# The last LayerNorm of tiles 0 to 3 split over ScalarE, VectorE and GpSimd in a two-layer diffusion trunk

## The chip, the core and the metric

The kernel is one program on one core of a Trainium2 chip. Five engines run side by side, each through its own list of instructions: TensorE (PE in the profile), VectorE (DVE), ScalarE (ACT), GpSimd (POOL) and SyncE (SP), which here only issues DMAs. They meet through semaphores. The metric is the device time of one execution in microseconds (us); lower is better.

## What is computed

Two trunk layers run over 640 tokens of width 1024 (128 context tokens, 512 latent tokens). Each layer ends with a mixture of experts, two experts to a token, and a LayerNorm over its result. The change concerns this last LayerNorm of the second layer, whose result is the kernel's output:

```python
def layer_norm(x, g, b):
    xf = x.astype(F32)
    mu = jnp.mean(xf, axis=-1, keepdims=True)
    xc = xf - mu
    var = jnp.mean(xc * xc, axis=-1, keepdims=True)
    return (xc * lax.rsqrt(var + LN_EPS) * g.astype(F32) + b.astype(F32)).astype(x.dtype)
...
    y2 = hier_moe(h2, ...)
    x = layer_norm(alpha * x + gt_m * y2, lp["ln2_g"], lp["ln2_b"])
```

## The kernel before

The 640 tokens are five row tiles (T = 5) of 128 partitions by 1024 columns of f32; x3[:, t, :] is tile t, and it lies in the tensor xr. The order of the work is written out by hand: each engine has its own block of code for each stage, and semaphores tie them together. The last stage is `finish`. When it starts, xr holds the scaled residual, and the two expert rows of each token lie in DRAM (rows). GpSimd gathers them at the end of the second layer's block (line 1092): two indirect DMAs for each tile, ten in all, into pieces of mg and store.

In `finish`, the work on one tile is this.

- Adding the expert rows (`rows_added`). For tiles 0 and 1, VectorE adds the first gathered row itself (line 775) and the second in line 833. For tiles 2 to 4, TensorE adds the two gathered rows into PSUM with matmuls against the identity (`experts_summed`, line 756; 26 rows for warming stand before them at line 651), and VectorE adds that sum in line 833. Line 833 also leaves the sum along the row, which line 840 turns into minus the mean (mean_ready).
- Variance. ScalarE takes the squares of x minus the mean with their sum (line 822), then the root of it (line 823, std2_ready).
- Normalising. VectorE takes the reciprocal of the root (line 845), then (x - mean) times the row of scales (line 846; bcA[:, 2, :] is ln2_g, spread over the partitions, and lies in the tensor ar), then times the reciprocal plus the row of biases (line 847; bcA[:, 3, :] is ln2_b), and signals x2_done.
- Storing. SP waits for x2_done of tile t and stores the tile, 512 KB (line 809). When all five stores have landed, the program ends.

VectorE's list takes the tiles with one step of lag: sum and mean of tile t, then the normalising of tile t - 1. The small columns of the statistics lie in st. `step(...)` makes an engine wait for its own instruction.

GpSimd's list has nothing in `finish`: its last rows are the ten gathers and a wait of the second layer's block.

Of the kernel before, what the change touches and what calls it, by code (L numbers as in the profile page):

```python
# [8 lines left out]
ALU, ACT, AXL = mybir.AluOpType, mybir.ActivationFunctionType, mybir.AxisListType  # L9
# [5 lines left out]
T = 5  # L15
# [339 lines left out]
def build_program(nc, A):  # L355

    with ExitStack() as ctx:
        def sb(name, width, dt=F32, parts=P):
            return ctx.enter_context(nc.sbuf_tensor(name, [parts, width], dt))
# [21 lines left out]
        st = sb("st", 64)  # L381
# [12 lines left out]
        x3 = xr[:, :].rearrange("p (t d) -> p t d", t=T)  # L394
# [47 lines left out]
        bcA = ar[:, 0:4096].rearrange("p (v d) -> p v d", v=4)  # L442
# [301 lines left out]
        def experts_summed(pe, was, on, t):  # L744

            ps = on.wait_slot(pe, ("sum", t))
            if t == 2:
                pe.wait_ge(was.experts_done, 1)
                kept_running(ps, 50)
                pe.wait_ge(was.first_in[1], 16 * 3)  # L750
                kept_running(ps, 26)
            pe.wait_ge(was.yg_in[t - 1], 16 * 2)
            for h in range(2):
                cols = slice(512 * h, 512 * (h + 1))
                for w in range(2):
                    last = nc.tensor.matmul(ps[:, cols], ident, yg[t][w][:, cols], start=w == 0, stop=w == 1, skip_group_check=True)
            last.then_inc(on.filled, 1)
# [9 lines left out]
        def rows_added(dve, step, was, on, t):  # L767

            x = x3[:, t, :]
            if t == 0:  # L770
                dve.wait_ge(was.ln_rows, 16 * 4)
                dve.wait_ge(was.x1_done, T)
            if t < 2:
                dve.wait_ge(*((was.yg_in[0], 16 * 2) if t else (was.first_in[0], 16 * 3)))
                step(nc.vector.tensor_tensor(x, x, yg[t][0], ALU.add))
                if t == 0:
                    dve.wait_ge(was.first_in[1], 16 * 3)
                return yg[t][1]
            return on.wait_filled(dve, ("sum", t))
# [21 lines left out]
        def finish(block, was, on):  # L801

            squares = br[:, 5120:5120 + D]

            @block.sync
            def _(sp):
                for t in range(T):
                    sp.wait_ge(on.x2_done, t + 1)
                    sp.dma_start(y_out[P * t:P * (t + 1), :], x3[:, t, :]).then_inc(on.out_stored, 16)
                sp.wait_ge(on.out_stored, 16 * T)  # L810

            @block.tensor
            def _(pe):
                for t in range(2, T):
                    experts_summed(pe, was, on, t)

            @block.scalar
            def _(act):
                step = Steps(act, act_step, act_steps)
                for t in range(T):  # L820
                    act.wait_ge(on.mean_ready, t + 1)
                    step(nc.scalar.activation(squares, x3[:, t, :], ACT.Square, bias=st[:, 56 + t:57 + t], accum_out=st[:, 12 + t:13 + t]))
                    nc.scalar.activation(st[:, 40 + t:41 + t], st[:, 12 + t:13 + t], ACT.Sqrt, scale=1.0 / D, bias=eps).then_inc(on.std2_ready, 1)

            @block.vector
            def _(dve):
                step = Steps(dve, dve_step, dve_steps)
                V = nc.vector
                for t in range(T + 1):
                    if t < T:  # L830
                        x = x3[:, t, :]
                        out = rows_added(dve, step, was, on, t)
                        last = V.tensor_tensor_reduce(out=x, in0=x, in1=out, scale=1.0, scalar=0.0, op0=ALU.add, op1=ALU.add,
                                                      accum_out=st[:, 24 + t:25 + t])
                        if t < 2:
                            step(last)
                        else:
                            last.then_inc(on.dve_moved, 1)
                            on.wait_moved(dve, ("sum", t))
                        V.tensor_scalar(st[:, 56 + t:57 + t], st[:, 24 + t:25 + t], -1.0 / D, None, ALU.mult).then_inc(on.mean_ready, 1)  # L840
                    if t:
                        x = x3[:, t - 1, :]
                        dve.wait_ge(on.mean_ready, t)
                        dve.wait_ge(on.std2_ready, t)
                        V.reciprocal(st[:, 49 + t:50 + t], st[:, 39 + t:40 + t])
                        step(V.scalar_tensor_tensor(out=x, in0=x, scalar=st[:, 55 + t:56 + t], in1=bcA[:, 2, :], op0=ALU.add, op1=ALU.mult))
                        V.scalar_tensor_tensor(out=x, in0=x, scalar=st[:, 49 + t:50 + t], in1=bcA[:, 3, :], op0=ALU.mult, op1=ALU.add)\
                            .then_inc(on.x2_done, 1)

        def layer(block, l, was, on):  # L850

# [1781 lines left out]
        with nc.Block() as block:  # L2633
            start(block)
            for l in range(DEPTH):
                layer(block, l, stages[l - 1] if l else None, stages[l])
            finish(block, stages[DEPTH - 1], stages[DEPTH])
# [24 lines left out]
```

## Time and profile before

| | us |
|---|---|
| median of 3 runs | 2034.86 (2032.9 to 2035.55) |
| the profiled execution's own time | 2031.18 |
| its span, on which all rows below stand | 2029.1 |
| VectorE's first instruction in `finish` starts | 1999.48 |
| VectorE's last instruction ends | 2026.03 |
| from there to the span's end | 3.07 |

The span is the profiled part of an execution; its own time has 2.08 us around it. The rows of the profile give an instruction's start, its duration and what it waited for. Times in the text are microseconds from the start of the span, so that the last stage runs from about 1999 to 2029.

### The profile page before, as it was taken

How to read it: one execution, taken by the hardware profiler on the slowest of the kernel's cores; microseconds unless marked ns; L12 is line 12 of the kernel's file. 1: busy time of each engine (PE TensorE's matmuls, PEld its weight loads, DVE VectorE, ACT ScalarE, POOL GpSimd, SP SyncE). 2: the span in 40 equal slices, each digit the busy share in tenths (PEclk: the TensorE clock that was granted, in tenths of full speed). 3: DMA queues.
4: the chain of work that ended last, by engine and by line, in shares of the span. 5: the costliest groups of instructions: out<-in, count | busy, mean ns of one | idle time of the engine just before them, and what ended most of it. 6: DMA issues, size and time to landing. Idle time of an engine off the chain costs nothing.

```text
span 2029.1 us, 25598 instructions
## 1 busy us (share of the span) xinstructions
PE 1936.8 (95%) x10181; PEld 1283.9 (63%) x10181; DVE 962.5 (47%) x1822; ACT 477.7 (24%) x877; POOL 138.8 (7%) x195
## 2 busy tenths in 40 slices
PE   6999999999999998999899999999999999989996
PEld 3787776667766785433467777756677677743333
DVE  2255235544444577433373553354444446673335
ACT  1342124333331001000043422242334210100001
POOL 2000000000010003000030010000000100030002
PEclk8999999999999998999999999999999999999998
DMA  9692112423245517999672212133332422479985
GB/s 364 228 324 65 50 52 75 144 99 110 91 148 178 186 57 261 349 369 344 253 232 93 63 55 63 32 112 110 117 104 84 166 73 104 146 288 344 357 334 190
DMA packets 138567, 345.58 MB, mean 170 GB/s; under 512 B 10368, under 2 KB 82608, under 8 KB 128784
## 3 DMA queue, kind: packets, MB, share of 16 engines
q1 hardware_dynamic: 110992, 248.98, 35.6%
q0 software_dynamic: 20832, 72.23, 9.9%
q10 hardware_dynamic: 6624, 22.70, 2.7%
q8 instruction: 85, 1.39, 0.3%
q14 instruction: 34, 0.28, 0.0%
HBM read 286.40 MB, written 60.10 MB: 171 GB/s over the span
## 4 chain that ended last, share of the span: by engine, by line
PE 82%; DVE 7%; DMA 6%; ACT 2%; issue 1%; POOL 0%; SPq 0%; POOLq 0%; DVEq 0%; ACTq 0%
PE PS L1100 77%; PE PS L1104 4%; DMA store<-in_expert_w_up_dram 3%; DMA ar<-in_ada_w_dram 1%; DVE ar L1923 1%; DMA mg<-rows_h,whole 1%; ACT ar L1660 1%; DVE xr L1923 1%; ACT store L1660 0%; DVE mg L1923 0%; ACT xr L1660 0%; DVE ar L2145 0%; DVE st L1929 0%; DMA mg<-rows,whole 0%; DVE ar L2143 0%
## 5 line engine op out<-in xcount | busy, mean ns | idle before, releaser
L1100 PE MATMUL PS<-store 128*128 128x320 f32 (+2 forms) x3360 | 882.6, 422 | 11.9 <-ACT ar L1660 3.9
L1100 PEld LDWEIGHTS PS<-store 128*128 128x128 f32 (+1 forms) x3360 | 622.5, 188 | 246.8 <-issue 29.6
L1100 PE MATMUL PS<-store,mg 128*64 (+2 forms) x2152 | 499.7, 534 | 14.0 <-DVE mg L2540 5.3
L1100 PEld LDWEIGHTS PS<-store,mg 128*64 128x64 f32 (+1 forms) x2152 | 232.1, 155 | 227.6 <-issue 203.6
L1660 ACT ACTIVATE xr<-PS 128x320 f32<-128x320 f32 (+1 forms) x156 | 63.7, 414 | 419.7 <-PE PS L1100 419.6
L1923 DVE TENSOR_TENSOR store<-store 128x512 f32<-128x512 f32 (+1 forms) x168 | 118.3, 727 | 80.0 <-PE PS L1100 76.2
L1923 DVE TENSOR_TENSOR xr<-PS,xr 128x320 f32<-128x320 f32 x96 | 44.7, 487 | 179.2 <-ACT xr L1660 161.8
L1660 ACT ACTIVATE mg<-PS 128x256 f32<-128x256 f32 x66 | 25.3, 384 | 399.9 <-PE PS L1100 258.7
L1660 ACT ACTIVATE ar<-PS 128x640 f32<-128x640 f32 (+5 forms) x114 | 57.8, 543 | 233.8 <-PE PS L1104 170.9
L1923 DVE TENSOR_TENSOR mg<-PS,mg 128x256 f32<-128x256 f32 x33 | 14.0, 424 | 188.9 <-ACT mg L1660 188.9
L1660 ACT ACT_TABLE_LOAD x78 | 100.1, 1283 | 1.4
L1100 PE MATMUL PS<-ar,store 64*128 64x256 f32 (+2 forms) x480 | 79.3, 386 | 2.1 <-DVE xr L1923 0.9
L1104 PEld LDWEIGHTS PS<-const,mg 128*128 128x128 f32 x386 | 41.5, 141 | 53.8 <-issue 52.3
L1923 DVE TENSOR_TENSOR store<-PS,store 128x320 f32<-128x320 f32 x48 | 22.3, 486 | 104.0 <-ACT store L1660 95.2
L1100 PE MATMUL PS<-xr,store 128*128 128x320 f32 x256 | 71.5, 432 | 0.0
L1100 PEld LDWEIGHTS PS<-ar,store 64*128 64x128 f32 (+1 forms) x480 | 55.3, 187 | 21.0 <-issue 5.7
L1923 DVE TENSOR_TENSOR ar<-PS,ar 128x256 f32<-128x256 f32 (+1 forms) x86 | 36.7, 428 | 67.1 <-PE PS L1100 38.2
L651 PE MATMUL PS<-const 128*128 128x128 f32 x370 | 56.5, 324 | 9.0 <-ACTq L1909 8.5
L1660 ACT ACTIVATE ar<-ar,sm 128x513 f32<-128x513 f32 (+2 forms) x80 | 55.9, 699 | 31.3 <-DVE sm L2276 31.0
L1660 ACT ACTIVATE store<-PS 128x320 f32<-128x320 f32 (+1 forms) x68 | 31.8, 480 | 128.1 <-PE PS L1100 123.2
L1100 PEld LDWEIGHTS PS<-xr,store 128*128 128x128 f32 x256 | 48.6, 190 | 20.3
L651 PEld LDWEIGHTS PS<-const 128*128 128x128 f32 x370 | 54.3, 173 | 11.2 <-ACTq L1909 10.2
(265 smaller groups left out, 1705.4 us busy)
## 6 DMA issues: line engine op xcount, KB each, us to landing
store<-in_w_in_dram SPq DMA_DIRECT2D x50, 1024.0 KB, 6.2
store<-in_ada_w_dram SPq DMA_DIRECT2D x43, 1024.0 KB, 5.4
store<-in_expert_w_gate_dram SPq DMA_DIRECT2D x33, 1024.0 KB, 8.4
store<-in_expert_w_up_dram SPq DMA_DIRECT2D x33, 1024.0 KB, 10.7
store<-in_expert_w_down_dram SPq DMA_DIRECT2D x33, 1024.0 KB, 5.6
rows<-const POOLq DMA_DIRECT2D x2, 8960.0 KB, 35.7
rows<-ar ACTq DMA_DIRECT2D x33, 512.0 KB, 8.9
mg<-rows SPq DMA_DIRECT2D x27, 512.0 KB, 12.4
```

The costliest lines, as they stand in the source:

```text
L651: nc.tensor.transpose(ps[:, 0:P], ident, ident)
L1100: return nc.tensor.matmul(out, lhsT, rhs, start=start, stop=stop, skip_group_check=True)
L1104: return nc.tensor.transpose(out, in_, ident[0:n, 0:n])
L1660: return nc.scalar.activation(out, in_, func, **kw)
L1923: return V.tensor_tensor(out, a, b, op)
```

## The change

The old lines 845 to 847 stay as they are for tile 4 alone; its end is now signalled with a semaphore of the layer before that is no longer in use at this point (was.var2_ready), since x2_done is counted up by GpSimd. For tiles 0 to 3 the work is divided:

- VectorE takes the reciprocal and multiplies minus the mean with it, a column of one number for each row (rs_ready).
- ScalarE takes x times the reciprocal plus that column (x_norm). It stands in ScalarE's list behind the squares and root of the next tile.
- VectorE multiplies with the row of scales (x1_done). In its list this stands behind sum, mean and reciprocal two tiles later.
- GpSimd adds the row of biases (x2_done).
- SP stores tiles 0 to 3 on x2_done and tile 4 on VectorE's signal.

```diff
--- before.py
+++ after.py
@@ -805,7 +805,10 @@
             @block.sync
             def _(sp):
                 for t in range(T):
-                    sp.wait_ge(on.x2_done, t + 1)
+                    if t < T - 1:
+                        sp.wait_ge(on.x2_done, t + 1)
+                    else:
+                        sp.wait_ge(was.var2_ready, T + 1)
                     sp.dma_start(y_out[P * t:P * (t + 1), :], x3[:, t, :]).then_inc(on.out_stored, 16)
                 sp.wait_ge(on.out_stored, 16 * T)
 
@@ -821,6 +824,17 @@
                     act.wait_ge(on.mean_ready, t + 1)
                     step(nc.scalar.activation(squares, x3[:, t, :], ACT.Square, bias=st[:, 56 + t:57 + t], accum_out=st[:, 12 + t:13 + t]))
                     nc.scalar.activation(st[:, 40 + t:41 + t], st[:, 12 + t:13 + t], ACT.Sqrt, scale=1.0 / D, bias=eps).then_inc(on.std2_ready, 1)
+                    if t:
+                        act.wait_ge(was.rs_ready, T + t)
+                        nc.scalar.activation(x3[:, t - 1, :], x3[:, t - 1, :], ACT.Identity, scale=st[:, 49 + t:50 + t], bias=st[:, 59 + t:60 + t])\
+                            .then_inc(was.x_norm, 1)
+
+            @block.gpsimd
+            def _(pool):
+                pool.wait_ge(was.ln_rows, 16 * 4)
+                for t in range(T - 1):
+                    pool.wait_ge(was.x1_done, T + t + 1)
+                    nc.gpsimd.tensor_tensor(x3[:, t, :], x3[:, t, :], bcA[:, 3, :], ALU.add).then_inc(on.x2_done, 1)
 
             @block.vector
             def _(dve):
@@ -839,13 +853,19 @@
                             on.wait_moved(dve, ("sum", t))
                         V.tensor_scalar(st[:, 56 + t:57 + t], st[:, 24 + t:25 + t], -1.0 / D, None, ALU.mult).then_inc(on.mean_ready, 1)
                     if t:
-                        x = x3[:, t - 1, :]
                         dve.wait_ge(on.mean_ready, t)
                         dve.wait_ge(on.std2_ready, t)
-                        V.reciprocal(st[:, 49 + t:50 + t], st[:, 39 + t:40 + t])
-                        step(V.scalar_tensor_tensor(out=x, in0=x, scalar=st[:, 55 + t:56 + t], in1=bcA[:, 2, :], op0=ALU.add, op1=ALU.mult))
-                        V.scalar_tensor_tensor(out=x, in0=x, scalar=st[:, 49 + t:50 + t], in1=bcA[:, 3, :], op0=ALU.mult, op1=ALU.add)\
-                            .then_inc(on.x2_done, 1)
+                        step(V.reciprocal(st[:, 49 + t:50 + t], st[:, 39 + t:40 + t]))
+                    if 1 <= t < T:
+                        V.tensor_tensor(st[:, 59 + t:60 + t], st[:, 55 + t:56 + t], st[:, 49 + t:50 + t], ALU.mult).then_inc(was.rs_ready, 1)
+                    if t >= 2:
+                        x = x3[:, t - 2, :]
+                        dve.wait_ge(was.x_norm, T + t - 1)
+                        V.tensor_tensor(x, x, bcA[:, 2, :], ALU.mult).then_inc(was.x1_done, 1)
+                x = x3[:, T - 1, :]
+                step(V.scalar_tensor_tensor(out=x, in0=x, scalar=st[:, 55 + T:56 + T], in1=bcA[:, 2, :], op0=ALU.add, op1=ALU.mult))
+                V.scalar_tensor_tensor(out=x, in0=x, scalar=st[:, 49 + T:50 + T], in1=bcA[:, 3, :], op0=ALU.mult, op1=ALU.add)\
+                    .then_inc(was.var2_ready, 1)
 
         def layer(block, l, was, on):
```

The end of VectorE's list shows what stands around the last tiles; xr is the tile, ar holds the rows of scales and biases, st the statistics, PS is PSUM. Line 833 is the sum. Before, from the sum of tile 4 on:

```order
L833 ISA xr,st<-xr,PS 128x1024 [waits filled_2]
L833 ISA st 128x1
L840 TENSOR_SCALAR st<-st 128x1 [waits dve_moved_2]
L845 RECIPROCAL st<-st 128x1 [waits std2_ready_2,mean_ready_2]
L846 SCALAR_TENSOR_TENSOR xr<-xr,st,ar 128x1024
L847 SCALAR_TENSOR_TENSOR xr<-xr,st,ar 128x1024 [waits dve_step]
L845 RECIPROCAL st<-st 128x1 [waits std2_ready_2,mean_ready_2]
L846 SCALAR_TENSOR_TENSOR xr<-xr,st,ar 128x1024
L847 SCALAR_TENSOR_TENSOR xr<-xr,st,ar 128x1024 [waits dve_step]
```

After, from the sum of tile 4 on (the first three rows are sum, its accumulator, and mean):

```order
L847 ISA xr,st<-xr,PS 128x1024 [waits filled_2]
L847 ISA st 128x1
L854 TENSOR_SCALAR st<-st 128x1 [waits dve_moved_2]
L858 RECIPROCAL st<-st 128x1 [waits std2_ready_2,mean_ready_2]
L860 TENSOR_TENSOR st<-st 128x1 [waits dve_step]
L864 TENSOR_TENSOR xr<-xr,ar 128x1024 [waits x_norm_1]
L858 RECIPROCAL st<-st 128x1 [waits std2_ready_2,mean_ready_2]
L864 TENSOR_TENSOR xr<-xr,ar 128x1024 [waits x_norm_1,dve_step]
L866 SCALAR_TENSOR_TENSOR xr<-xr,st,ar 128x1024
L867 SCALAR_TENSOR_TENSOR xr<-xr,st,ar 128x1024 [waits dve_step]
```

Behind the mean of tile 4 there stood four instructions over a whole tile: two for tile 3 and two for tile 4. Now there stand the scales of tile 2, the scales of tile 3, each with a wait for ScalarE (x_norm), and the same two for tile 4.

ScalarE's list has likewise grown by four rows: the root of each of tiles 1 to 4 is followed by the normalising of the tile before it, so that squares and root of tile 4 stand ahead of the normalising of tile 3, which comes last.

GpSimd's list at its end (the gathers of line 1092, 1112 after the change, and then the end of the block), before:

```order
L1092 DMA mg<-rows,whole 128x1024
L1092 DMA store<-rows,whole 128x1024
L1092 DMA mg<-rows,whole 128x1024
L1092 DMA store<-rows,whole 128x1024
L2633 UNCONDITIONAL_BRANCH [waits mod_rows_in_1]
```

After:

```order
L1112 DMA store<-rows,whole 128x1024
L832 UNCONDITIONAL_BRANCH [waits mod_rows_in_1]
L837 ISA
L837 TENSOR_TENSOR xr<-xr,ar 128x1024 [waits x1_done_1,ln_rows_1]
L837 TENSOR_TENSOR xr<-xr,ar 128x1024 [waits x1_done_1] x3
L2653 UNCONDITIONAL_BRANCH
```

Four additions have come behind the gathers, and ahead of the first of them stands a row without operands (ISA) that the list before has not got there; the only other one of its kind is GpSimd's very first row in both programs.

## Rows read from the trace of the kernel before

**Rows 1.** The page of the kernel before: span, busy time, chain by engine.

```profile
span 2029.1 us, 25598 instructions
...
PE 82%; DVE 7%; DMA 6%; ACT 2%; issue 1%; POOL 0%; SPq 0%; POOLq 0%; DVEq 0%; ACTq 0%
```

**Rows 2.** Timeline, DVE: start us, us, engine line op, tiles, [idle before].

```profile
2011.62 1.22 DVE L833 CUSTOM_DVE_ANT_0 xr<-xr,PS 128x1024 f32<-128x1024 f32 x1 [1.54 <-PE PS L756]
...
2015.55 1.21 DVE L833 CUSTOM_DVE_ANT_0 xr<-xr,PS 128x1024 f32<-128x1024 f32 x1
...
2019.46 1.21 DVE L833 CUSTOM_DVE_ANT_0 xr<-xr,PS 128x1024 f32<-128x1024 f32 x1
...
2020.72 0.15 DVE L840 TENSOR_SCALAR st<-st 128x1 f32<-128x1 f32 x1
...
2020.88 1.26 DVE L846 SCALAR_TENSOR_TENSOR xr<-xr,st,ar 128x1024 f32<-128x1024 f32 x1
...
2024.75 1.28 DVE L847 SCALAR_TENSOR_TENSOR xr<-xr,st,ar 128x1024 f32<-128x1024 f32 x1
```

**Rows 3.** Timeline, TensorE: last pair of matmuls of tiles 2, 3 and 4.

```profile
2010.56 1.02 PE L756 MATMUL PS<-store,const 128*128 128x512 f32 x2
...
2014.10 1.02 PE L756 MATMUL PS<-store,const 128*128 128x512 f32 x2
...
2017.71 1.02 PE L756 MATMUL PS<-store,const 128*128 128x512 f32 x2
```

**Rows 4.** Timeline, ScalarE, tile 4.

```profile
2020.91 1.15 ACT L822 ACTIVATE store<-xr,st 128x1024 f32<-128x1024 f32 x1 [2.35 <-DVE st L840]
...
2022.18 0.29 ACT L823 ACTIVATE st<-st,const 128x1 f32<-128x1 f32 x1
```

**Rows 5.** SP's last store: timeline, time to landing, and rate (--windows).

```profile
2026.07 0.33 SPq L809 DMA_DIRECT2D out_y_dram<-xr  x1
...
out_y_dram<-xr SPq DMA_DIRECT2D x1, 512.0 KB, 2.6
...
2027.00:2028.00 1.00, 0.00 (x0) 0.00 (x0) 0.00 (x0) 0.00 (x0) 0.00 (x0) 0.50 0.97 401
```

**Rows 6.** Lines by form: nearest rows for the new instructions.

```profile
L764 ACT ACTIVATE xr<-xr,st 128x1024 f32<-128x1024 f32 x5 | 6.2, 1241 | 2.1 <-DVE st L798 2.1
...
L1923 DVE TENSOR_TENSOR xr<-xr,ar 128x1024 f32<-128x1024 f32 x10 | 11.9, 1221 | 0.2
...
L686 POOL MEMSET w<- 128x512 f32 x1 | 0.5, 528 | 0.0
...
L685 POOL MEMSET ar<- 128x256 f32 x1 | 0.3, 311 | 0.0
```

**Rows 7.** Timeline, GpSimd: the program's first row.

```profile
0.22 0.10 POOL L2657 MEMSET const-float32-0.0<- 128x1 f32 x1 [0.22 <-issue]
```

**Rows 8.** Timeline, GpSimd's gather issues beside VectorE's instructions.

```profile
2001.76 1.23 DVE L833 CUSTOM_DVE_ANT_0 xr<-xr,store 128x1024 f32<-128x1024 f32 x1 [1.06 <-DMA store<-rows,whole]
2001.82 1.98 POOL L1092 DMA_INDIRECT store<-rows,whole  x1 [0.30 <-issue]
...
2004.10 0.94 POOL L1092 DMA_INDIRECT mg<-rows,whole  x1 [0.30 <-issue]
...
2004.82 1.22 DVE L775 TENSOR_TENSOR xr<-xr,mg 128x1024 f32<-128x1024 f32 x1 [1.63 <-DMA store<-rows,whole]
2005.35 1.50 POOL L1092 DMA_INDIRECT store<-rows,whole  x1 [0.30 <-issue]
...
2007.50 1.27 DVE L846 SCALAR_TENSOR_TENSOR xr<-xr,st,ar 128x1024 f32<-128x1024 f32 x1
...
2008.41 1.17 POOL L1092 DMA_INDIRECT store<-rows,whole  x1 [0.30 <-issue]
```

**Rows 9.** DMA issues 2008 to 2016, the last two gathers, us to landing.

```profile
mg<-rows,whole POOLq DMA_INDIRECT x1, 6.2
store<-rows,whole POOLq DMA_INDIRECT x1, 6.6
```

## Prediction

> **What bounds the kernel now.** The page comes first. TensorE is 82% of the chain that ended last, over a span of 2029.1 us [rows 1]; but the change touches only the last stage, where another engine sets the end, so the timeline of that stage decides. There VectorE goes without a gap: the sum of tile 3 starts at 2015.55, that of tile 4 at 2019.46, 3.91 us a tile, and its last instruction runs from 2024.75 to 2026.03 [rows 2]. TensorE's sums are nearly as slow. Its last matmuls end at 2011.58, 2015.12 and 2018.73 [rows 3], and the first of these released VectorE's sum of tile 2 after 0.04 us (2011.62, with the wait shown) [rows 2]. So tile 3's sum could start 0.39 us earlier and tile 4's 0.69 us earlier, and no more, however much is taken off VectorE. Behind VectorE's last instruction stands only SP's store: issued at 2026.07, landed 2.6 us later, span over at 2029.1, 3.07 us after VectorE's end [rows 5].
>
> The sum of the change is made on this span. The profiled execution took 2031.18 us and the median of the runs is 2034.86, 3.7 us more; I add the difference to the median. A measurement of this kernel tells a change from none at about 0.2%, 4.1 us.
>
> **VectorE and ScalarE alone.** For each of tiles 0 to 3, VectorE loses two instructions of 1.26 and 1.28 us and gains one of 1.22 us (a TENSOR_TENSOR on two f32 tiles in SBUF) [rows 2, 6] and a column of about 0.1 us: about 1.2 us less a tile. That is covered by TensorE. The new timeline: the sum of tile 3 starts at 2015.16 (TensorE's end and 0.04) and that of tile 4 at 2018.77. Mean follows its sum by 1.26 us (2019.46 to 2020.72) [rows 2], so tile 4's mean stands at 2020.03. Reciprocal and column of tile 3 are done at about 2020.4. The scales of tile 2 run from 2020.4 to 2021.6.
>
> ScalarE now holds the end of the next step. Its squares started 0.19 us after the mean, and the root ended at 2022.47, 1.75 us after it [rows 4]. Normalising costs 1.24 us, the same operation on the same shape as line 764 [rows 6]. Tile 3's stands behind tile 4's root, so it ends at 2020.03 + 1.75 + 0.03 + 1.24 = 2023.05. Only then can VectorE scale tile 3 (2023.1 to 2024.3), and only then come the two instructions of tile 4, to 2026.9. That is 0.85 us later than the 2026.03 of before: a saved 0.69 us at the sum, and then the old 2.6 us for tile 3 replaced by a wait to 3.02 us behind the mean and 1.22 us of work. A tile's step on ScalarE (1.56 us of squares and root, and 1.24 us) is 2.8 us and stays under TensorE's 3.6 us, so it becomes no bound in the middle.
>
> **GpSimd: the additions.** The trace has no elementwise addition on GpSimd. Its nearest rows are MEMSETs, 311 ns for 256 columns and 528 ns for 512, so 0.85 ns a column: 0.96 us for 1024 columns written, without a read [rows 6]. With two reads and a write one after the other at that pace it would be 2.7 us, with the two reads in turn and the write beside them 1.8 us. The bounds are 0.96 and 2.7; two tiles read and one written is nearer to the upper, and I take 2.3. GPSIMD Engine Reference of the Trainium skill, section 3.1, measures 4497 ns for 2048 columns of f32, half of which is 2.25 us; the sum by it would be 0.2 us lower.
>
> **GpSimd: the row ahead of the additions.** The list shows an ISA row without operands ahead of the first addition. Another such row opens the program, and there the first MEMSET already starts at 0.22 us [rows 7], so the lower bound is nothing. But that one sits where the engine needs nothing new, and this one appears only because an operation of another kind comes. If it fetches that operation's code from DRAM, it costs trips to DRAM. The last two gathers took 6.2 and 6.6 us from issue to landing [rows 9], and a store in quiet 2.6 us [rows 5]. I take one trip beside the gathers and one in quiet, 6.2 + 2.6 = 8.8 us; the upper bound is two trips at 6.2 us, 12.4 us. It starts when the list reaches it, behind the last gather, which ended at 2008.41 + 1.17 = 2009.58 [rows 8], and 0.3 us of issue: 2009.9. The scales of tile 0 are ready at about 2014.5, so 4.6 us of it are hidden. With 8.8 us the first addition starts at 2018.7. The GPSIMD Engine Reference of the Trainium skill, section 2.1, says that the first call to a freshly loaded kernel pays about 6 us that no row of the profile shows. By it the additions would begin at 2015.9 and the end come 1.6 us earlier than I forecast. Whether a kernel is freshly loaded here no row tells.
>
> **GpSimd and VectorE at once.** The rows show that VectorE holds up GpSimd. Left alone, a gather's issue takes 0.94 us (at 2004.10). Where VectorE runs an instruction with two inputs in SBUF, it ends 0.81 us behind that instruction, each time: 2001.82 + 1.98 = 2003.80 against VectorE's 2001.76 + 1.23 = 2002.99; 2006.85 against 2006.04; 2009.58 against 2008.77 [rows 8]. So GpSimd stands still until VectorE's instruction has ended. The other direction, VectorE held by GpSimd, no row shows, since gathers hardly read SBUF. SBUF — State Buffer of the Trainium skill, section "Who interferes with whom", says that whichever starts first holds the shared ports for its whole instruction, and the other fully blocks, when VectorE has two SBUF inputs and GpSimd reads SBUF. Its first half is what the rows show.
>
> I take it that both directions hold. The sum of tiles 2 to 4 reads PSUM and one tile of SBUF, so it isn't held; the scales and both instructions of tile 4 are. Each in its turn, with 8.8 us for the ISA row:
>
> - addition 0: 2018.7 to 2021.0; scales of tile 2 wait from 2020.4, 2021.0 to 2022.2
> - addition 1: to 2024.5; scales of tile 3 wait from 2023.1, 2024.5 to 2025.7
> - addition 2: to 2028.0; first of tile 4: to 2029.3
> - addition 3: to 2031.6; second of tile 4: to 2032.9
>
> From there the old 3.07 us: 2036.0, or 6.9 us more than 2029.1. The store of tile 3 goes out at 2031.6 and is out of the way. If VectorE instead keeps its turn from the scales of tile 3 to the first of tile 4, which has no wait between them, the last to end is addition 3, at 2032.9, and the store of tile 4 goes out right behind tile 3's; 512 KB at 401 GB/s are 1.3 us [rows 5], so +8.2 us. I take the first, **2034.86 + 6.9 = 2041.8 us**, 0.34% slower.
>
> At the bounds, the rest as above: additions of 0.96 us give +1.9 us, of 2.7 us +8.5 us; an ISA row of 6.2 us +5.3 us.
>
> **The rivals.**
>
> 1. *The row ahead costs under 4.6 us*, so that it is hidden, and the ports are still held in turn. Additions 0 to 2 then fit in beside the sums; the scales of tile 3 end at 2025.1, first of tile 4 2026.4, addition 3 2028.7, second 2030.0, end 2033.1: +4.0 us, 2038.9, on the line of what can be told. For it speaks the row at 0.22 us; against it, that the row appears just where a new operation comes.
> 2. *The ISA row costs 12.4 us.* Addition 0 starts at 2022.3, all four and the last three instructions of VectorE stand one behind the other, addition 3 ends at 2035.3, and two stores follow: +10.6 us, 2045.5.
> 3. *Not slower: neither engine holds the other.* One mechanism: an addition reads in pieces that VectorE's inputs slip between. Then VectorE ends at 2026.9, the additions at 2018.7 + 9.2 = 2027.9, and two stores behind: 2032.3, +3.2 us, 2038.1, and +1.9 us where the row ahead is hidden. It decides as long as the row ahead costs under about 9.7 us (beyond it, even this is 4.1 us slower). Against it speak the 0.81 us that came three times; for it, that they show issues of gathers and not additions.
> 4. *Faster.* VectorE's end would have to come before 2026.03, and for that tile 3's normalising be done by 2022.2 rather than 2023.05, and all of GpSimd's work be hidden. TensorE's sum of tile 4 at 2018.73 would have to be earlier by 0.9 us; nothing in the rows gives that. Even two instructions saved are 1 us, 0.05%.
>
> **How the numbers follow.** Both engines held, row ahead 6 to 9 us: 50%. Rival 2: 12%. Rival 1: 13%, half of it over the line. Rival 3: 20%, a little of it over the line. Cheap additions with held ports, within the line: 2%. Faster: 3%. Slower 0.70, same 0.27, faster 0.03. The likeliest case's own range is +5.3 to +8.5 us, 2040.1 to 2043.4. The range of 8 in 10 reaches from the no-load end of rival 3 (+1.9 us) to rival 2 (+10.6 us): 2036.7 to 2045.5, widened at the ends by the spread of a median to 2036.5 to 2046.0.
>
> **What the changed profile would show.** Right: a gap of 8 to 9 us on GpSimd between the last gather and the first addition, which isn't explained by VectorE; additions of some 2.3 us or longer, ending behind 2030; VectorE's last instructions apart from one another or stretched; sums of tiles 3 and 4 released by TensorE at 2015.2 and 2018.8; SP's last store later than 2030. Wrong: a first addition right behind the scales of tile 0 (rival 1), additions that overlap VectorE's 1.22 us instructions with both at their usual length (rival 3), or a VectorE that ends before 2026.

## The result and the profile after

The changed kernel takes 2042.05 us (median of 5 runs, 2038.67 to 2045.08). The runs of before, of which there are five now, have a median of 2032.9 us (2030.83 to 2035.55). The ratio is 1.004, 95% interval 1.0028 to 1.0053: 0.4% slower. The profiled execution took 2038.67 us with a span of 2036.2 us, 7.1 us over that of before [rows 1]. I had put 2041.8 us, and 2036.0 us for the span. The number came out, but two of the terms behind it did not. The difference itself is 9.2 us between the medians, because the median of before is now 2.0 us lower than the 2034.86 us that I had added 6.9 us to; by the interval it is 5.7 to 10.8 us.

Two executions don't reach the last stage at the same time. TensorE's last sum ends at 2016.21 + 1.02 = 2017.23 here and at 2018.73 before [rows 3], 1.50 us apart although nothing in front has changed. So I measure from there. Before, VectorE ends 7.31 us behind it and the span 10.36 us; now VectorE ends 11.25 us behind it and the span 18.99 us. The last stage has grown by **8.6 us** (0.3 us of it comes from the run of before and not from the change, as shown behind the table of the experiments).

The timeline of the changed kernel from TensorE's last pair and the sum of tile 4 on:

```profile
2016.21 1.02 PE L756 MATMUL PS<-store,const 128*128 128x512 f32 x2
...
2017.27 1.22 DVE L847 CUSTOM_DVE_ANT_0 xr<-xr,PS 128x1024 f32<-128x1024 f32 x1 [0.36 <-PE PS L756]
...
2018.53 0.15 DVE L854 TENSOR_SCALAR st<-st 128x1 f32<-128x1 f32 x1
...
2018.81 0.55 DVE L860 TENSOR_TENSOR st<-st 128x1 f32<-128x1 f32 x1
2019.28 1.21 DVE L864 TENSOR_TENSOR xr<-xr,ar 128x1024 f32<-128x1024 f32 x1
...
2020.19 1.23 ACT L829 ACTIVATE xr<-xr,st 128x1024 f32<-128x1024 f32 x1
...
2020.57 2.34 POOL L837 TENSOR_TENSOR xr<-xr,ar 128x1024 f32<-128x1024 f32 x1 [1.23 <-DVE xr L864]
2021.52 2.48 DVE L864 TENSOR_TENSOR xr<-xr,ar 128x1024 f32<-128x1024 f32 x1 [0.95 <-ACT xr L829]
2023.92 1.27 DVE L866 SCALAR_TENSOR_TENSOR xr<-xr,st,ar 128x1024 f32<-128x1024 f32 x1
2024.08 3.31 POOL L837 TENSOR_TENSOR xr<-xr,ar 128x1024 f32<-128x1024 f32 x1 [1.17 <-DVE xr L864]
2025.23 3.24 DVE L867 SCALAR_TENSOR_TENSOR xr<-xr,st,ar 128x1024 f32<-128x1024 f32 x1
```

Where rows 2 showed VectorE without a gap, two of its instructions are now stretched, and the reader can work out by what. The scales of tile 3 (line 864 at 2021.52) take 2.48 us instead of 1.22 us and end at 2024.00, that is 1.09 us behind the addition that ended at 2020.57 + 2.34 = 2022.91. Line 867 takes 3.24 us instead of 1.28 and ends 1.08 us behind the addition that ended at 2024.08 + 3.31 = 2027.39. And that addition took 3.31 us instead of 2.35, and ended 2.20 us behind line 866 (2025.19). Each has stood still until the other was nearly through. Even line 860, on one column, took 0.55 us instead of 0.16 beside an addition.

The first addition, and what stood in front of it:

```profile
2006.24 0.96 POOL L1112 DMA_INDIRECT store<-rows,whole  x1 [0.30 <-issue]
...
2012.02 1.22 DVE L864 TENSOR_TENSOR xr<-xr,ar 128x1024 f32<-128x1024 f32 x1
...
2013.39 2.37 POOL L837 TENSOR_TENSOR xr<-xr,ar 128x1024 f32<-128x1024 f32 x1 [6.19 <-DVE xr L864]
...
L837 POOLq MODIFY_POOL_CONFIG  x2: 37/37/37, 2007.2 to 2007.2; - x2
```

The last gather ends at 2007.20, the two MODIFY_POOL_CONFIG rows of line 837 (the row called ISA in the list) follow at once, and the first addition starts at 2013.39, 0.15 us behind the scales of tile 0 (2012.02 + 1.22). No 8.8 us stand between them. This addition ran until 2015.76, beside VectorE's sum of tile 3 (2013.83, 1.22 us), which reads PSUM and one tile of SBUF, and neither was stretched.

The end of the program. First what SP waited for, in the changed kernel:

```profile
SPq L2653 <- PEq L2653: 4.6, 1, 4.6
SPq L2653 <- DMA out_y_dram<-xr: 2.5, 1, 2.5
```

Its last store goes out at 2028.50 and has landed 2.9 us after its issue (2.6 us before [rows 5]); 2.5 us of that stand as SP's wait. But then it waits 4.6 us for the other engines. The wait is put down to TensorE's queue, which had long been done. Who was late stands among the rows of the program's closing line (L2653; L2633 before; duration ns min/median/max, first and last start):

```profile
L2653 POOLq DRAIN  x1: 11933/11933/11933, 2024.0 to 2024.0; - x1
L2653 DVEq DRAIN  x1: 3282/3282/3282, 2025.2 to 2025.2; - x1
...
L2653 SPq DRAIN  x1: 13/13/13, 2031.5 to 2031.5; - x1
L2653 SPq EVENT_SEMAPHORE  x1: 17/17/17, 2036.2 to 2036.2; - x1
```

Every engine has a DRAIN among its closing rows. GpSimd's ran from 2024.04 for 11.93 us, to 2035.97 (here and below the start of a DRAIN is given to two decimals from the trace's own record of it; the view rounds it). GpSimd's last addition had ended at 2027.39: **8.6 us** with nothing on GpSimd, after which the program ended at once (2036.2). The same line of the kernel before shows that this is not new:

```profile
L2633 POOLq DRAIN  x1: 19353/19353/19353, 1999.9 to 1999.9; - x1
```

There it ran from 1999.93 to 2019.28, 9.7 us behind the last gather, and nobody waited for it.

### The profile page after: what moved, and what is told of

It reads as the page before. It is cut to its first block, busy times and chain, and to the rows that moved or that the text cites. A ratio compares the mean times of both kernels' runs of the same rounds, so it can differ in the third digit from the quotient of the medians.

```text
span 2036.2 us, 25610 instructions
## 1 busy us (share of the span) xinstructions
PE 1934.2 (95%) x10181; PEld 1281.1 (63%) x10181; DVE 962.1 (47%) x1822; ACT 482.6 (24%) x881; POOL 148.2 (7%) x199
## 4 chain that ended last, share of the span: by engine, by line
PE 82%; DMA 7%; DVE 6%; ACT 2%; issue 1%; POOL 1%; SPq 0%; ACTq 0%; DVEq 0%; POOLq 0%
PE PS L1120 76%; PE PS L1124 4%; DMA store<-in_expert_w_up_dram 3%; DMA ar<-in_ada_w_dram 1%; DVE ar L1943 1%; DMA mg<-rows_h,whole 1%; PE PS L756 1%; ACT ar L1680 1%; DVE xr L1943 1%; DMA store<-rows,whole 1%; PE PS L651 1%; ACT store L1680 1%; DVE mg L1943 0%; ACT xr L1680 0%; DVE ar L2165 0%
## 5 line engine op out<-in xcount | busy, mean ns | idle before, releaser
L1124 PE MATMUL PS<-const,mg 128*128 128x128 f32 x386 | 57.8, 282 | 3.4 <-DMA mg<-rows_h,whole 3.0
```

What stands on the lines that cost most here:

```text
L1124: return nc.tensor.transpose(out, in_, ident[0:n, 0:n])
```

## The experiments

Theory A: the loss has three parts, a wait for ScalarE, the two engines holding each other, and the DRAIN behind GpSimd's last addition, which sets the end. Rival, the prediction's: the hold and the row ahead of the additions explain it. Seven kernels were timed in three rounds beside the kernel before on the same chip, and one (e7) was run once. All times behind TensorE's last sum are taken from the profiled execution, as above. Single runs of one kernel lie up to 13 us apart, so a difference under 2 us is told from the rows and not from the medians.

**One late GpSimd instruction (e1, e3).** The kernel before, with GpSimd given one tiny instruction at the very end (the two edits in one cut; the notes behind # are not in the code):

```diff
+            @block.gpsimd
+            def _(pool):
+                pool.wait_ge(on.x2_done, T)
+                pool.memset(vst[:, 0:1], 0.0)                 # e1
+                nc.gpsimd.tensor_tensor(vst[:, 0:1], st[:, 56:57], st[:, 57:58], ALU.add)   # e3, in its place
```

> The kernel before with one GpSimd MEMSET of 128x1 added, which waits for the last tile (VectorE's end). Nothing is left out. Theory A (GpSimd's DRAIN at the end of the program lasts some 8.6 us behind GpSimd's last instruction, as in the changed kernel, 2027.39 to 2035.97, whatever that instruction is): the MEMSET ends at about VectorE's end + 0.2 us, the DRAIN 8.6 us later, and the span is 5.7 us longer than before, about 0.28%. Theory A2 (only an instruction that needs the MODIFY_POOL_CONFIG rows has the long DRAIN): the DRAIN ends within 0.3 us of the MEMSET, SP's store ends last, time as before within 0.1%.

> The kernel before with one GpSimd TENSOR_TENSOR of 128x1 added, which waits for the last tile (VectorE's end), its result unused. Nothing is left out. Theories A and A2: long DRAIN, 8.6 us behind that instruction, span 5.7 us longer than before, 0.28%. Theory A3 (the long DRAIN comes from the volume of the additions or from the gathers in front of them, not from a late GpSimd instruction): DRAIN within 0.5 us, time as before. The MODIFY_POOL_CONFIG rows run behind the gathers and are hidden in all three.

e1: 2039.69 us against 2034.73 us, ratio 1.0027 (1.0013 to 1.0042). e3: 2039.99 us, ratio 1.0032 (1.0017 to 1.0046). One MEMSET of 0.10 us costs 5 us by the medians, and e1's span ends 6.2 us later behind TensorE's last sum than before's. Rows of e1, timeline and closing line:

```profile
2029.61 1.28 DVE L852 SCALAR_TENSOR_TENSOR xr<-xr,st,ar 128x1024 f32<-128x1024 f32 x1
2030.92 0.33 SPq L809 DMA_DIRECT2D out_y_dram<-xr  x1
2030.95 0.10 POOL L815 MEMSET vst<- 128x1 f32 x1 [19.28 <-DVE xr L852]
...
L2638 POOLq DRAIN  x1: 8687/8687/8687, 2030.9 to 2030.9; - x1
...
L2638 SPq DRAIN  x1: 13/13/13, 2033.7 to 2033.7; - x1
```

The DRAIN from 2030.93 ends at 2039.62, 8.57 us behind the MEMSET (2031.05); SP's own had ended at 2033.7. e3 gives the same 8.57 us behind its TENSOR_TENSOR. So it needs neither an addition of any size nor an operation of a new kind: A2 and A3 fall.

**A DRAIN in between (e5).**

```diff
             def _(pool):
+                pool.drain()
                 pool.wait_ge(was.ln_rows, 16 * 4)
```

> The changed kernel with one more GpSimd DRAIN between the gathers and the additions. Nothing is left out. Theory D1 (the DRAIN's 8.6 us clears up once behind the gathers, and a second one with no DMA in between is short, as the 0.19 us at the program's start): the early DRAIN ends some 9 us behind the last gather, so the first addition starts about 3 to 4 us later than in the changed kernel; the DRAIN at the end lasts under 0.5 us behind the last addition, and SP's store ends last; the span is 2 to 4.5 us shorter than the changed kernel's. Theory D2 (every DRAIN of GpSimd behind the start costs 8.6 us): the end's DRAIN is as long as before, and the span is as long as the changed kernel's or some us longer.

The two DRAINs of this kernel, and its last addition:

```profile
L834 POOLq DRAIN  x1: 18305/18305/18305, 2000.5 to 2000.5; - x1
...
L2654 POOLq DRAIN  x1: 3422/3422/3422, 2029.7 to 2029.7; - x1
...
2008.38 0.94 POOL L1113 DMA_INDIRECT store<-rows,whole  x1 [0.30 <-issue]
2019.04 2.35 POOL L838 TENSOR_TENSOR xr<-xr,ar 128x1024 f32<-128x1024 f32 x1 [9.72 <-issue]
...
2029.70 3.31 POOL L838 TENSOR_TENSOR xr<-xr,ar 128x1024 f32<-128x1024 f32 x1 [1.16 <-DVE xr L865]
```

The early DRAIN ended at 2000.51 + 18.30 = 2018.81, 9.5 us behind the last gather (2009.32), and held the first addition back to 2019.04, 1.8 us later behind TensorE's sums than in the changed kernel (3 to 4 us expected). The one at the end started at 2029.67, took 3.42 us and ended at 2033.09, 0.07 us behind the last addition. D1 holds: the 8.6 us are paid once, by whichever DRAIN comes first behind the gathers; D2 falls. The time was 2040.0 us, ratio 1.0035 (1.002 to 1.0051): what the end gave back, the late first addition took in part, for VectorE ends 1.8 us later than in the changed kernel. From TensorE's last sum the span is 16.34 us, 2.65 us less than in the changed kernel.

**No DRAIN of GpSimd at the end (e8).**

```diff
-        with nc.Block() as block:
+        with nc.Block(no_gpsimd_drain=True) as block:
```

> The changed kernel with the block closed without GpSimd's DRAIN (every other engine still drains; all of GpSimd's results are waited for by SP, and its gathers by TensorE and VectorE). Nothing is left out. Theory A (the DRAIN's end sets the program's end): the span ends about 0.3 us behind the landing of SP's last store, 4.5 us shorter than the changed kernel's against TensorE's last sum; median about 2037 to 2038 against the runs of before, 0.15 to 0.2% over them. Rival (the ports alone): as the changed kernel.

2036.26 us against 2033.12 us, ratio 1.0011 (0.9996 to 1.0025): what is left of the changed kernel's loss of 0.4% is no longer told from nothing. The median is a little under the 2037 to 2038 us expected. SP's waits in this kernel:

```profile
SPq L2653 <- DMA out_y_dram<-xr: 2.5, 1, 2.5
...
SPq L2653 <- PEq L2653: 0.2, 1, 0.2
```

The 4.6 us have become 0.2 us. The span ends 14.60 us behind TensorE's last sum, 4.39 us before the changed kernel's (4.5 expected); VectorE's 11.24 us are unchanged.

**Nothing on GpSimd (e4).** GpSimd's block is taken out (not shown in the cut), and VectorE makes the additions:

```diff
-                        V.tensor_tensor(x, x, bcA[:, 2, :], ALU.mult).then_inc(was.x1_done, 1)
+                        step(V.tensor_tensor(x, x, bcA[:, 2, :], ALU.mult))
+                        V.tensor_tensor(x, x, bcA[:, 3, :], ALU.add).then_inc(on.x2_done, 1)
```

> The changed kernel with the additions of tiles 0 to 3 on VectorE behind its scales; GpSimd has nothing in the last stage. Nothing is left out. This leaves the ScalarE part of the change alone. From the rows: VectorE's end comes about 2.6 us later than before relative to TensorE's last sum (a wait for ScalarE behind the mean of tile 4, and two instructions each for tiles 2 and 3 there), then the 3.07 us of before; span about 2.6 us over before (0.13%) and 2 to 4.5 us under the changed kernel, all instructions at their lone length (1.22 and 1.28 us). If instead the ScalarE part were the cause of the loss, the span would be within 1 us of the changed kernel's.

2035.7 us against 2034.73 us, ratio 1.0006 (0.9995 to 1.0017). VectorE ends 10.43 us behind TensorE's last sum, 3.1 us later than before (2.6 expected), and the span 13.48 us behind it. All its instructions have their lone length. Against the changed kernel 5.5 us are gone, more than the 2 to 4.5 us expected. So the ScalarE part is not the main cause; but nor does it help. This kernel doesn't isolate it, since VectorE here adds the biases in instructions of their own; e6 does.

**Additions replaced by writes (e6).** This kernel leaves the row of biases out of tiles 0 to 3:

```diff
-                    nc.gpsimd.tensor_tensor(x3[:, t, :], x3[:, t, :], bcA[:, 3, :], ALU.add).then_inc(on.x2_done, 1)
+                    pool.memset(yg[t][0], 0.0).then_inc(on.x2_done, 1)
```

> The changed kernel with each of GpSimd's four additions replaced by a MEMSET of 128x1024 f32 into a gathered piece that is no longer used; the row of biases is left out of tiles 0 to 3. Theory P1 (either engine holds the other for the whole of any instruction that uses SBUF): VectorE's scales of tile 3 and second instruction of tile 4 are still longer than 1.3 us where a MEMSET lies beside them. Theory P2 (the hold is over reads: an instruction of VectorE with two inputs in SBUF against one of GpSimd that reads): all of them take 1.22 to 1.28 us, the MEMSETs 0.96 to 1.0 us, and VectorE ends some 10.4 us behind TensorE as without GpSimd (11.25 in the changed kernel). The DRAIN behind the last MEMSET stays 8.6 us in both, but starts about 2 us earlier: span 1.5 to 2.5 us shorter than the changed kernel's.

The timeline, VectorE and GpSimd at the end:

```profile
2027.09 1.23 DVE L864 TENSOR_TENSOR xr<-xr,ar 128x1024 f32<-128x1024 f32 x1 [0.97 <-ACT xr L829]
2028.24 1.28 DVE L866 SCALAR_TENSOR_TENSOR xr<-xr,st,ar 128x1024 f32<-128x1024 f32 x1
2028.38 0.95 POOL L837 MEMSET mg<- 128x1024 f32 x1 [1.69 <-DVE xr L864]
2029.55 1.28 DVE L867 SCALAR_TENSOR_TENSOR xr<-xr,st,ar 128x1024 f32<-128x1024 f32 x1
```

The MEMSET of tile 3 lies wholly beside line 866, and neither is longer than alone (0.95 and 1.28 us); the scales of tile 3 are back at 1.23 us and line 867 at 1.28 us. VectorE ends 8.03 us behind TensorE's last sum, and not the 10.4 us that I had put for P2, which was e4's, where VectorE adds the biases as well. P1 falls and P2 fits: GpSimd's instruction that only writes neither holds nor is held. The evidence is this one overlap, and the MEMSET also writes another tensor than the addition did. The hold costs 11.25 - 8.03 = **3.2 us**, as much as the two stretched instructions together (1.26 + 1.96). What is left, over before, 8.03 - 7.31 = **0.7 us**, is the wait for ScalarE (less by another measure, behind the table). The time was 2039.0 us, ratio 1.0026 (1.0011 to 1.0042): the DRAIN still ends the program, 8.59 us behind the last MEMSET. The span is 3.6 us shorter than the changed kernel's and not the expected 1.5 to 2.5 us, because GpSimd's last instruction ends 3.6 us earlier.

**The row ahead of the additions (e7), run once.**

```diff
+                nc.gpsimd.tensor_tensor(vst[:, 0:1], bcA[:, 2, 0:1], bcA[:, 3, 0:1], ALU.add)
                 for t in range(T - 1):
```

> The changed kernel with one GpSimd TENSOR_TENSOR of 128x1 (result unused) behind the MODIFY_POOL_CONFIG rows that waits for nothing, ahead of the four additions; nothing is left out. It shows when GpSimd can run its first instruction of that kind. My prediction had 8.8 us; the changed kernel bounds it at 6.1 us (2007.24 to 2013.39). Theory: if code is fetched, the tiny instruction starts 3 to 6 us behind the MODIFY_POOL_CONFIG rows; if nothing is fetched, within 0.5 us. The span is the changed kernel's in both.

Rows of the line of the tiny addition, and the first of the others:

```profile
L835 POOLq MODIFY_POOL_CONFIG  x2: 42/42/42, 2009.2 to 2009.2; - x2
L835 POOL TENSOR_TENSOR vst<-ar x1: 209/209/209, 2009.3 to 2009.3; 128x1 f32<-128x1 f32 x1
...
2008.25 0.95 POOL L1113 DMA_INDIRECT store<-rows,whole  x1 [0.30 <-issue]
...
2016.83 2.36 POOL L838 TENSOR_TENSOR xr<-xr,ar 128x1024 f32<-128x1024 f32 x1 [7.32 <-DVE xr L865]
```

The tiny addition starts at 2009.30, behind MODIFY_POOL_CONFIG rows that end at 2009.27: 0.03 us, and it takes 0.21 us. Nothing is fetched that anyone waits for. The run took 2041.48 us.

**The split for three tiles (e2).** Tiles 3 and 4 by VectorE alone. SPLIT is 3; the last five lines stand in the loop in place of those behind it, and SP's, ScalarE's and VectorE's other conditions follow (not shown):

```diff
-                for t in range(T - 1):
+                for t in range(SPLIT):
                     pool.wait_ge(was.x1_done, T + t + 1)
...
+                    if t > SPLIT:
+                        x = x3[:, t - 1, :]
+                        step(V.scalar_tensor_tensor(out=x, in0=x, scalar=st[:, 55 + t:56 + t], in1=bcA[:, 2, :], op0=ALU.add, op1=ALU.mult))
+                        V.scalar_tensor_tensor(out=x, in0=x, scalar=st[:, 49 + t:50 + t], in1=bcA[:, 3, :], op0=ALU.mult, op1=ALU.add)\
+                            .then_inc(was.var2_ready, 1)
```

> The changed kernel with the split for tiles 0 to 2 only; tiles 3 and 4 both go by VectorE alone as before. Nothing is left out. Theory A (long DRAIN behind the last addition): the last addition ends near 2022.9 on the changed kernel's clock, 4.5 us earlier, so the DRAIN ends near 2031.5, about where SP's last store ends; the span is 4 to 5 us shorter than the changed kernel's. Rival (the length comes from engines that hold each other at the ports in turn, as predicted, and the DRAIN only follows it): one addition of 2.4 us and its waits fewer, 2.5 to 3.5 us shorter, and the DRAIN still 8.6 us only by chance.

2040.87 us against 2034.73 us, ratio 1.0034 (1.0016 to 1.0053). The span ends 15.41 us behind TensorE's last sum, 3.6 us before the changed kernel's, between the two forecasts of 4 to 5 and 2.5 to 3.5 us. This run alone would not have told them apart. Its rows show why theory A's figure was too high:

(timeline, VectorE and GpSimd)

```profile
2030.75 1.27 DVE L868 SCALAR_TENSOR_TENSOR xr<-xr,st,ar 128x1024 f32<-128x1024 f32 x1
2030.90 3.31 POOL L838 TENSOR_TENSOR xr<-xr,ar 128x1024 f32<-128x1024 f32 x1 [1.16 <-DVE xr L865]
2032.06 3.24 DVE L869 SCALAR_TENSOR_TENSOR xr<-xr,st,ar 128x1024 f32<-128x1024 f32 x1
...
2036.73 1.28 DVE L869 SCALAR_TENSOR_TENSOR xr<-xr,st,ar 128x1024 f32<-128x1024 f32 x1
```

The third addition now falls on tile 3's two instructions. It took 3.31 us and stretched line 869 to 3.24 us. It ended at 2034.21, 6.6 us behind TensorE's last sum (2027.64) and not the some 5.7 us that I had put.

Where the end stands in each kernel, in us behind the end of TensorE's last sum, worked out from each profile as above:

| kernel | VectorE ends | GpSimd's last instruction ends | its DRAIN behind that | span ends |
|---|---|---|---|---|
| before | 7.31 | (gather, before the sum's end) | 9.7 | 10.36 |
| changed | 11.25 | 10.16 | 8.59 | 18.99 |
| e1, a late MEMSET | 7.60 | 7.76 | 8.57 | 16.56 |
| e3, a late tiny addition | 7.59 | 7.87 | 8.57 | 16.67 |
| e2, three tiles | 10.38 | 6.58 | 8.59 | 15.41 |
| e4, nothing on GpSimd | 10.43 | (gather) | 9.1 | 13.48 |
| e5, a DRAIN in between | 13.07 | 11.98 | 0.07 | 16.34 |
| e6, MEMSETs for additions | 8.03 | 6.52 | 8.59 | 15.35 |
| e7, a tiny addition first | 11.17 | 10.09 | 8.59 | 18.91 |
| e8, no DRAIN at the end | 11.24 | 10.16 | none | 14.60 |

In e1 and e3, where nothing ahead of VectorE's end differs from before, it stands at 7.60 and 7.59 and not at 7.31. The rows tell why: TensorE's weight load for the last tile, in the run of before:

```profile
2015.03 0.30 PEld L756 LDWEIGHTS PS<-mg,const 128*128 128x128 f32 x2 [0.74 <-DMA store<-rows,whole]
```

Only there does TensorE wait for the last gather (issued at 2008.41, landed 6.6 us later [rows 8, 9]). Its sums of tiles 2 to 4 end 3.53 and 3.61 us apart, against 3.43 us in every other run. VectorE's list of before goes without a gap from the sum of tile 2 on, so it ends 0.3 us less behind TensorE's late last sum. 0.3 us of the 8.6 us is therefore this run's gather and not the change, and against e1 and e3 the wait for ScalarE is 0.4 us.

None of these points to a version that beats the kernel before: with the DRAIN gone (e8), VectorE still ends at 11.24 us: the wait for ScalarE and the hold cost more than the shorter list of VectorE gives.

## Why the prediction was right, and where not

The time was right; of the likeliest case behind it, the hold was right, and the row ahead and the end were not. Up to VectorE's last instruction the kernel did what rival 1 describes, which I had given 13%: the first addition came right behind the scales of tile 0, as its sign had it. Rival 1's time, 2038.9 us, fell short by the DRAIN, which no rival had.

- **TensorE lets the sums of tiles 3 and 4 go early, and no more.** Right: VectorE's sums wait for TensorE (0.60 and 0.36 us), and that of tile 4 starts at 2017.27, 0.04 us behind TensorE's end.
- **The wait for ScalarE costs 0.85 us.** Right in kind: 0.7 us by e6 against the run of before, on which the 0.85 us stood, and 0.4 us against e1 and e3; the normalising took 1.22 to 1.23 us.
- **An addition takes 2.3 us.** 2.34 to 2.37 us where it isn't held. The estimate by the GPSIMD Engine Reference of the Trainium skill, section 3.1, 2.25 us, would have been 0.1 us short.
- **The ISA row costs 8.8 us.** This term fails. e7 shows 0.03 us behind it. I took it as a fetch of code because it appeared with a new kind of operation, and that argument was all that it stood on. The row at the program's start [rows 7], my bound of nothing, was not of its kind. GpSimd's first row in the trace of before is this one, and there is no MODIFY_POOL_CONFIG in that trace:

```profile
L2657 POOLq INC_SWDGE_SEM  x1: 27/27/27, 0.1 to 0.1; - x1
```

The Trainium skill's 6 us for the first call to a freshly loaded kernel (GPSIMD Engine Reference, section 2.1) isn't seen here either: e7 has 0.03 us. Whether another state of the engine would pay it, no run shows.
- **Both engines hold each other in turn.** Right, and it was my rival 1 that had its true setting: without the 8.8 us it put VectorE's end at 2030.0, 11.27 us behind TensorE's 2018.73, and the changed kernel has 11.25 us. That the two agree so closely is in part luck: on the way its steps are up to 0.4 us early (the scales of tile 3 end 6.8 us and not 6.4 us behind TensorE), and a held instruction ends 1.08 us behind the other and not 1.28 us. The Trainium skill's page SBUF — State Buffer (Who interferes with whom) says that the hold needs a GpSimd instruction that reads SBUF and not one that only writes it. e6 agrees (0.95 and 1.28 us side by side), and the other runs add that a column of one number is held as well.
- **"From there the old 3.07 us."** This is the step that failed. SP was through 3.07 us behind VectorE (2028.47 to the end of SP's own DRAIN at 2031.54; 2.84 us before), but the program ended 4.7 us after that, 0.2 us behind GpSimd's DRAIN. I had read the time between VectorE's end and the span's end as SP's alone, since GpSimd had been quiet for 16 us, and never asked what GpSimd itself does at the end. The DRAIN stood among the closing line's rows of before with its 19.4 us.

The sum of the parts is 0.7 (ScalarE) + 3.2 (hold) + 4.7 (from VectorE's end to the span's end, 7.74 instead of 3.05 us) = 8.6 us, the 18.99 - 10.36 above. The prediction's 6.9 us had 4.0 us of it right, and filled the rest with a wait of 2.9 us that doesn't exist, while one of 4.7 us that does was missing. That the span was 2036.2 against my 2036.0 is chance: the two errors, and the 1.5 us by which this execution came to its last stage earlier, cancel.

## What to carry to other kernels

Before giving GpSimd a piece of work near the end of a program that has used it for DMAs, look for its DRAIN among the closing rows: its last instruction has to end about 9 us before everything else does, or the program waits; here even one column written late cost 5 us. An addition moved from VectorE to GpSimd doesn't run beside VectorE's instructions with two inputs in SBUF: what cost VectorE 1.28 us became 2.35 us during which VectorE can't do such work. And a stage in which VectorE is full, but TensorE's last result is ready only 0.7 us before VectorE takes it, has 0.7 us to give, whatever is moved.

## What the runs showed of the hardware that I had not expected

- A DRAIN of GpSimd behind indirect DMAs ended 8.57 to 8.59 us after its last instruction in six kernels (MEMSET or TENSOR_TENSOR, 128x1 or 128x1024, 16 to 22 us behind the last gather), and 9.1 to 9.7 us after the last gather where that was the last. A second one, with no DMA in between, ended after 0.07 us (e5), and the one at the program's start after 0.05 us. On what the 8.6 us depend, the number of DMAs or something else, wasn't tried, and no run here was without gathers.
- VectorE's TENSOR_TENSOR on one column (128x1, both inputs in SBUF) took 0.39 and 0.55 us instead of 0.16 beside a GpSimd addition: it ended 0.00 and 0.02 us behind that. In e5 the same row took 2.23 us, and the sum of tile 4, behind it in the list, started at 2022.47, 1.4 us after TensorE had it ready (2021.04).
- The MODIFY_POOL_CONFIG rows took 0.04 us each, and the first TENSOR_TENSOR behind them started 0.03 us later (e7). They stand only in kernels with a TENSOR_TENSOR on GpSimd: before, e1, e4 and e6, with gathers and MEMSETs alone, have none.
